# Two more load slots before the attention's window part, the attended rows stored by pairs of heads, and softmax steps moved by quarter tiles

## Chip, cores, metric

One Trainium2 chip, all 8 NeuronCores. Each core runs the same program on its own 64 of the 512 tokens and reads every weight itself. The time is the device time of the slowest core, in microseconds (us), taken as the median of several executions.

## The reference, cut to what matters

One layer of a decoder, float32, 512 tokens of width 2048:

```
u = RMSNorm(x)
q,k,v,gate,a | sq,sk,sv = u @ W_in            # two groups of heads
A = gated linear attention(q,k,v,a), 4 heads of 256, then RMSNorm per head, times silu(gate)
B = softmax(sq sk^T / 8, window 128, one sink logit per head) sv, 16 heads of 64
h = x + concat(A, B) @ W_out
h = h + (silu(causal_conv3(RMSNorm(h) @ W_gate)) * (RMSNorm(h) @ W_up)) @ W_down   # width 5632
y = RMSNorm(h)
```

## The kernel before

The weights come in *tiles* of 1 MB (128 partitions x 2048 float32: four k-tiles of 128 rows, 512 columns). There are 188 tiles, numbered 0 to 187, and their order is the program. Tiles 0 to 3 are the keys of group A, 4 to 7 (half size) the keys and values of group B, 8 to 15 the queries of group B, 16 to 19 and 20 to 27 the queries and the gate of group A. Tiles 28 to 31 (`W_XT`) are not weights but the tokens of the window: TensorE weights them with A's scores and so makes the *attended rows*, which ScalarE and VectorE write as a high and a low part (`attended_hi`, L803; `attended_lo`, L1128). Tiles 32 to 39 (`W_GV`, four for heads 0 and 1, four for heads 2 and 3) turn the attended rows into A's output, 40 to 55 (`W_WO`) are `W_out`, and 56 to 187 are eleven blocks of the feed-forward part (gate, up and down, four tiles each).

Most tiles are multiplied at float32 accuracy by splitting: ScalarE copies a rounded high part (`split_hi`, L700), VectorE subtracts for the low part (`split_lo`, L973), and TensorE does three products (`three`, L1309 to L1311). From tile 48 on whole tiles are split, before it halves (two of the four k-tiles).

SBUF is full, so the landing places of the loads are a ring of *slots* of 1 MB that is written out by hand. `HOLDS` gives every slot its first and last tile: seven `own` slots from the start to the end, and others on memory that is idle for a while or from some tile on (`W_ROPE` = 33, `W_DECAY` = 34, `W_SUMS` = 37, `W_QUERY` = 39, `W_SCORED` = 42, `W_LATE` = 51, ...). Each load takes the slot, among those open to its tile, that was filled longest ago. SyncE issues all loads in order (L535 to L556). For each it waits until the tile that was in the slot has been multiplied (`slots_used`), or, for the first load into a slot, for the event in `wait_place` that ends the memory's former use; a load that waits holds up all loads behind it. One queue serves them.

| loads | slot before, and what frees it |
|---|---|
| tiles 31, 32 | own6 (tile 22), own0 (tile 23) |
| 33, 34 | rope (queries of B done), decay (`qe_ready`) |
| 35, 36, 37 | own1 (24), own2 (25), sums (`e_key`, `e_query`) |
| 38 to 41 | own3 (26), query (27), own4 (29), own5 (30) |
| 42, 43, 44 | scored (31), own6 (31), own0 (32) |
| 49, 51, 52 | sums (37), late0 and late1 (39) |
| 62, 63, 64 | own2 (48), sums (49), own3 (50) |

The order of the small work around the tiles is also written out by hand, in *steps* s = 4 x tile + k-tile. At step s each engine does the splits due and, ahead of or after them, the other work whose constant equals s. For group B's softmax, once for each of two groups of 8 heads: TensorE makes scores (`S_SCORES`), VectorE adds the mask and takes maxima in two halves (`S_MAX`), ScalarE exponentials in two halves (`S_EXP`), TensorE turns the rows of probabilities (`S_PT`, L1322) and ScalarE copies them out (`swa_pT`, L785), TensorE multiplies them with the values (`S_PV`, L1497), VectorE scales the result into `mix` (`swa_out`, L1094), TensorE turns `mix` (`S_MIXS`) and ScalarE and VectorE split it (`mix_swa_hi`, `mix_swa_lo`), which tile 48 (first group) and tile 52 (second group) wait for. For group A: `S_GATED` (GpSimd's `gla_rstd`, L639, VectorE's `gla_gated`, L1142) and `S_MIXG` (TensorE turns it). Each engine is strictly in order, so what is written ahead of a wait must be done first.

## Time and profile before

| | us |
|---|---|
| three runs | 660.75, 662.5, 683.96 |
| median | 662.5 |
| profiled execution | 664.21 |
| its span on the slowest core, core 7 | 662.4 |
| spans of the eight cores | 654.1 to 662.4 |
| TensorE busy on core 7 | 597.6 (90%) |
| VectorE, ScalarE, GpSimd busy | 385.9, 343.3, 98.3 |
| bytes moved on core 7 | 201.96 MB, mean 305 GB/s |

The busy time of TensorE is the time in which some matmul was under way. The DMA share is the mean busy share of the core's 16 DMA engines: near 1.0 the loads are limited by their rate, below it by the slots. All rows below are of core 7.

### The profile page before, as it was taken

The page shows a single profiled execution, that of the slowest core. Times are in us where ns is not written, and L with a number is a line of the kernel's source. Part 1 is how long each engine was busy: PE and PEld are TensorE (multiplying, and loading weights), DVE is VectorE, ACT ScalarE, POOL GpSimd, SP SyncE. Part 2 cuts the span into 40 slices and gives each one's busy share as a digit, 9 for nine tenths or more (in the row PEclk, how much of TensorE's full clock was granted, in tenths as well). Part 3 has the DMA queues.
Part 4 walks back from the last instruction along what each step waited for, and adds up shares of the span by engine and source line. Part 5 has one row for each costly group of instructions (what it writes and reads, how often), then busy time and mean ns, then how long its engine had stood idle before and what let it go on. Part 6 is the DMA issues. An engine that isn't in the chain of part 4 may idle for free.

```text
span 662.4 us, 6555 instructions; the slowest of 8 cores (654.1 to 662.4 us)
## 1 busy us (share of the span) xinstructions
PE 597.6 (90%) x2488; PEld 365.5 (55%) x2488; DVE 385.9 (58%) x449; ACT 343.3 (52%) x399; POOL 98.3 (15%) x78
## 2 busy tenths in 40 slices
PE   2899999999999989999998989898988897988783
PEld 1688943344998555464655555555554535454462
DVE  0797423014687977736566666564746648272794
ACT  1762214323669585645555555463735536271664
POOL 1384034740001000200101010101010100001012
PEclk9899999999999999999999999898999999899897
DMA  8973499859689999999999999999999999999991
GB/s 126 330 284 139 180 291 329 332 195 307 260 292 337 323 336 338 336 345 339 347 327 327 338 348 345 339 320 346 338 349 342 324 345 338 346 343 337 334 306 36
DMA packets 28864, 201.96 MB, mean 305 GB/s; under 512 B 3294, under 2 KB 3550, under 8 KB 4894
## 3 DMA queue, kind: packets, MB, share of 16 engines
q1 hardware_dynamic: 28496, 200.07, 89.4%
q0 software_dynamic: 256, 1.20, 1.1%
q8 instruction: 20, 0.33, 0.2%
q10 hardware_dynamic: 80, 0.26, 0.2%
q14 instruction: 12, 0.10, 0.1%
HBM read 201.00 MB, written 0.52 MB: 304 GB/s over the span
## 4 chain that ended last, share of the span: by engine, by line
PE 58%; DMA 23%; ACT 7%; DVE 6%; issue 4%; POOL 1%; SPq 0%; POOLq 0%; ACTq 0%
PE ps L1410 16%; DMA raw_own<-ws 8%; PE ps L1428 6%; DMA raw_decay<-ws 6%; PE ps L1309 5%; PE ps L1310 5%; PE ps L1311 5%; DMA raw_turned<-ws 5%; DMA raw_sums<-ws 5%; PE ps L1420 4%; PE ps L1358 4%; PE ps L1370 4%; PE ps L1364 2%; DVE low_own L973 2%; ACT whi_extra L700 2%
## 5 line engine op out<-in xcount | busy, mean ns | idle before, releaser
L973 DVE TENSOR_TENSOR low_own<-raw_own,whi 128x1024 fp32r<-128x1024 f32 (+2 forms) x46 | 64.0, 1406 | 43.7 <-ACT whi L700 43.6
L700 ACT ACTIVATE whi<-raw_own 128x1024 fp32r<-128x1024 f32 (+2 forms) x46 | 53.1, 1165 | 45.8 <-PE ps L1311 24.3
L653 POOL TENSOR_TENSOR silu<-silu,rstd_bcast 128x256 f32<-128x256 f32 x11 | 23.0, 2093 | 338.3 <-ACT silu L863 338.3
L1410 PE MATMUL ps<-raw_own,query_rows 128*66 128x512 f32 x160 | 72.6, 602 | 0.0
L1309 PE MATMUL ps<-uT_hi,whi 128*128 128x512 f32 (+1 forms) x96 | 35.8, 373 | 15.9 <-DVE low_own L973 15.9
L1410 PEld LDWEIGHTS ps<-raw_own,query_rows 128*66 128x66 f32 x160 | 22.4, 142 | 44.3 <-issue 43.9
L973 DVE TENSOR_TENSOR low_own<-raw_own,whi_extra 128x2048 fp32r<-128x2048 f32 (+1 forms) x19 | 41.3, 2177 | 8.6 <-ACT whi_extra L700 8.6
L1428 PE MATMUL ps<-whi,hiddenT 128*128 128x512 f32 x88 | 38.4, 436 | 3.0 <-DVE hiddenT L1218 3.0
L1420 PE MATMUL ps<-whi,ub 128*128 128x512 f32 x88 | 37.1, 421 | 0.7 <-DVE low_late L973 0.4
L700 ACT ACTIVATE whi_extra<-raw_own 128x2048 fp32r<-128x2048 f32 (+1 forms) x19 | 34.3, 1812 | 3.0 <-DMA raw_own<-ws 3.0
L1311 PE MATMUL ps<-uT_lo,whi 128*128 128x512 f32 (+1 forms) x96 | 35.4, 369 | 0.0
L1420 PE MATMUL ps<-whi_last,ub 128*128 128x512 f32 x44 | 20.0, 455 | 14.1 <-DVE low_own L973 7.1
L973 DVE TENSOR_TENSOR low_own<-raw_own,whi_last 128x2048 fp32r<-128x2048 f32 (+1 forms) x15 | 29.9, 2002 | 4.8 <-ACT whi_last L700 4.8
L1420 PE MATMUL ps<-low_own,ub 128*128 128x512 f32 x80 | 32.6, 407 | 0.0
L1309 PEld LDWEIGHTS ps<-uT_hi,whi 128*128 128x128 f32 x96 | 18.8, 196 | 20.5 <-DVE low_own L973 16.7
L848 ACT ACTIVATE up_rows<-ps 128x512 f32<-128x512 f32 x11 | 6.5, 595 | 43.9 <-PE ps L1420 43.9
L1310 PE MATMUL ps<-uT_hi,low_own 128*128 128x512 f32 (+1 forms) x80 | 29.2, 366 | 0.0
L700 ACT ACTIVATE whi_last<-raw_own 128x2048 fp32r<-128x2048 f32 (+1 forms) x15 | 25.0, 1678 | 7.2 <-DMA raw_own<-ws 5.0
L981 DVE SCALAR_TENSOR_TENSOR uT_lo<-raw_own,params,uT_hi 128x512 fp32r<-128x512 f32 x16 | 19.1, 1223 | 16.3 <-ACT uT_hi L712 16.3
L1428 PE MATMUL ps<-low_own,hiddenT 128*128 128x512 f32 x72 | 28.1, 390 | 0.0
L973 DVE TENSOR_TENSOR low_mixed<-raw_mixed,whi 128x2048 fp32r<-128x2048 f32 x6 | 13.8, 2292 | 24.6 <-ACT whi L700 24.5
L973 DVE TENSOR_TENSOR low_decay<-raw_decay,whi 128x2048 fp32r<-128x2048 f32 (+1 forms) x7 | 13.9, 1986 | 19.5 <-ACT whi L700 19.4
(357 smaller groups left out, 1435.7 us busy)
## 6 DMA issues: line engine op xcount, KB each, us to landing
raw_own<-ws SPq DMA_DIRECT2D x87, 1024.0 KB, 18.7
raw_late<-ws SPq DMA_DIRECT2D x18, 1024.0 KB, 31.2
raw_decay<-ws SPq DMA_DIRECT2D x11, 1024.0 KB, 24.5
raw_sums<-ws SPq DMA_DIRECT2D x10, 1024.0 KB, 23.3
raw_scored<-ws SPq DMA_DIRECT2D x10, 1024.0 KB, 27.5
raw_keys<-ws SPq DMA_DIRECT2D x9, 1024.0 KB, 29.5
raw_gated<-ws SPq DMA_DIRECT2D x9, 1024.0 KB, 30.1
raw_mixed<-ws SPq DMA_DIRECT2D x8, 1024.0 KB, 32.1
```

Of the source, the lines that this page charges most:

```text
L653: pool.tensor_tensor(sg[:, :, :], sg[:, :, :], rB2[:, 0:OWN].rearrange("p (o t) -> p o t", o=1) .broadcast_to([P, 4, OWN]), ALU.mult).then ...
L700: act.activation(piece(whi, p), piece(raw, p), ACT.Copy).then_inc(hi_done, 1)
L973: dve.tensor_tensor(piece(low, p), piece(raw, p), piece(whi, p).bitcast(F32), ALU.subtract).then_inc(lo_done, 1)
L981: dve.scalar_tensor_tensor(out=ulo[:, kt, :], in0=chunk[:, WT * c:WT * c + WT], scalar=par[:, R_ATTN + kt:R_ATTN + kt + 1], in1=uhi[:, kt, ...
L1309: pe.matmul(dst, a[0], b[0], start=first, stop=False, skip_group_check=True)
L1310: pe.matmul(dst, a[1], b[0], start=False, stop=False, skip_group_check=True)
L1311: return pe.matmul(dst, a[0], b[1], start=False, stop=last, skip_group_check=True)
L1358: ins = pe.matmul(ps[7 - g][0:Q, :], uf[:, kt, :], unsplit(w, c), start=kt == 0, stop=kt == KT - 1, skip_group_check=True)
L1370: ins = pe.matmul(ps[5 - g][0:Q, :], uf[:, kt, :], unsplit(w, c), start=kt == 0, stop=kt == KT - 1, skip_group_check=True)
L1410: ins = pe.matmul(ps[0][0:Q, :], uf[:, kt, :], unsplit(w, c), start=first, stop=last, skip_group_check=True)
L1420: ins = pe.matmul(ps[1][:, :], ub[:, kt, :], part, start=first and n == 0, stop=last and n == 1, skip_group_check=True)
L1428: ins = pe.matmul(ps[4 + j][:, :], hT[:, b % 2, c, :], part, start=b == 0 and c == 0 and n == 0, stop=b == FB - 1 and c == QC - 1 and n == ...
```

## The change

- A slot `between` on the memory of `t1` (free once `ke_ready`, before the probabilities are written there) takes tile 31. A slot `mixing` on the memory of `mix` (free once B's queries have been turned, `sq_turned`) takes tile 36. VectorE's first maxima wait until tile 33 is used, its first write to `mix` until tile 36 is used.
- The attended rows are one buffer, ordered by pair of heads, then high or low, then k-tile. So the half of heads 0 and 1 is free after tile 35, and the slots `late0` and `late1` open from tile 49 instead of 51, and wait for tile 35 instead of tile 39. The writes L803 and L1128 now go to two stretches of 132 columns each.
- The first tiles of other slots move with it: sums stays at 37, rope 33 to 34, decay 34 to 35, query 39 to 41, scored 42 to 44, gated 56 to 55, mixed 68 to 64.
- Steps move by one to four quarter tiles: `S_GATED` 153, 163 to 151, 161; `S_PT` 156, 188 to 157, 190; `S_PV[1]` 191 to 195; `S_EXP[0][1]` 151 to 149; `S_MIXS[1]` 196 to 199. ScalarE's `swa_pT` stands at S_PT + 1, ahead of the splits of that step.

| loads | slot after, and what frees it |
|---|---|
| tiles 31, 32, 33 | between (`ke_ready`), own6 (22), own0 (23) |
| 34, 35, 36, 37 | rope, decay, mixing (`sq_turned`), sums |
| 38 to 41 | own1 (24), own2 (25), own3 (26), query (27) |
| 42, 43, 44, 45 | own4 (29), own5 (30), scored (31), own6 (32) |
| 48, 49, 50, 51 | decay (35), late0 and late1 (35), sums (37) |
| 53 to 56 | own2 (39), keys (39, scores of the second group), gated (`go_ready`, 2), own3 (40) |
| 62, 63, 64, 65 | decay (48), late0 (49), mixed (`mix_turned`, 4), late1 (50) |

```diff
--- before.py
+++ after.py
@@ -134,12 +134,17 @@
 
 
 BASE = 7
-W_EARLY, W_ROPE, W_DECAY, W_SUMS, W_QUERY, W_SCORED, W_LATE, W_KEYS, W_GATED, W_MIXED, W_TURNED = (
-    16, 33, 34, 37, 39, 42, 51, 54, 56, 68, 71)
+
+
+W_SCORES, W_MIX = 34, 37
+W_EARLY, W_BETWEEN, W_ROPE, W_DECAY, W_MIXING, W_SUMS, W_QUERY, W_SCORED, W_LATE, W_KEYS, W_GATED, W_MIXED, W_TURNED = (
+    16, 31, 34, 35, 36, 37, 41, 44, 49, 54, 55, 64, 71)
 HOLDS = {f"own{_r}": (0, NSLOT) for _r in range(BASE)}
 HOLDS["rows"] = 0, W_SQ + 4
 for _r in range(4):
     HOLDS[f"early{_r}"] = W_EARLY + _r, W_XT + 1
+HOLDS["between"] = W_BETWEEN, W_SCORES
+HOLDS["mixing"] = W_MIXING, W_MIX
 HOLDS["sums"] = W_SUMS, NSLOT
 HOLDS["decay"] = W_DECAY, NSLOT
 HOLDS["rope"] = W_ROPE, W_FFN - 6
@@ -181,10 +186,10 @@
 S_SOFTPLUS, S_SUMS, S_DECAY, S_SQOUT, S_SQT = (45, 46), 57, 70, (56, 61), 67
 S_KHI, S_QHI = 57, 96
 S_GQOUT, S_GQT, S_A = 79, 83, (90, 96)
-S_OSQ, S_GATED, S_MIXG = (146, 159), (153, 163), (158, 165)
-S_SCORES, S_PT, S_PV = (135, 161), (156, 188), (159, 191)
-S_MAX, S_EXP = ((136, 141), (169, 171)), ((142, 151), (171, 172))
-S_MIXS = (177, 196)
+S_OSQ, S_GATED, S_MIXG = (146, 159), (151, 161), (158, 165)
+S_SCORES, S_PT, S_PV = (135, 161), (157, 190), (159, 195)
+S_MAX, S_EXP = ((136, 141), (169, 171)), ((142, 149), (171, 172))
+S_MIXS = (177, 199)
 
 
 def build(nc, xw, xt, xq_in, pos, wsm, ws, wa_in, wau_in, par_in, cst_in, sinks, final_norm, out):
@@ -213,9 +218,10 @@
     uhi, o_u = place("uT_hi", [P, KT, WT], F32R)
     ulo, _ = place("uT_lo", [P, KT, WT], F32R)
 
-    xahi, _ = place("attended_hi", [P, KT, GH * Q], F32R, at=o_u)
-    xalo, o_xa = place("attended_lo", [P, KT, GH * Q], F32R, at=o_u + 4 * KT * GH * Q)
-    o_ahi = o_xa + 4 * KT * GH * Q
+
+    xa, o_xa = place("attended", [P, 2, 2, KT, 2 * Q], F32R, at=o_u)
+    o_ahi = o_xa + 8 * KT * GH * Q
+    assert 2 * SLOT <= 8 * KT * 2 * Q
     for n in range(2):
         ring_slot(f"late{n}", o_u + SLOT * n)
     for n in range(4):
@@ -253,6 +259,7 @@
     t2, o_t2 = place("t2", [P, GH, WT])
     ring_slot("sums", o_t2)
     prob, _ = place("prob", [Q, HB, KEYS], at=o_t)
+    ring_slot("between", o_t)
     xq, _ = place("h", [Q, DM], at=o_t)
     sqb, _ = place("x_squares", [P, QC * WT], at=o_t2)
     acc, _ = place("square_sums", [P, WT], at=o_ke)
@@ -273,6 +280,7 @@
     assert o_f + 16 * Q <= o_ke + 48 * DK - SLOT
     mix, o_m = place("mix", [Q, DM])
     ring_slot("rows", o_m)
+    ring_slot("mixing", o_m)
     ring_slot("mixed", o_m)
     sqrow, _ = place("sq_rows", [Q, SH * HD], at=o_m)
     ysh, _ = place("y_low", [OWN, DM], at=o_m)
@@ -484,6 +492,12 @@
             if slot.startswith("early"):
 
                 slots_used(sp, W_SQ)
+            elif slot == "between":
+
+                sp.wait_ge(ke_ready, 1)
+            elif slot == "mixing":
+
+                sp.wait_ge(sq_turned, 2)
             elif slot == "sums":
 
                 sp.wait_ge(e_key, 1)
@@ -502,7 +516,7 @@
                 slots_used(sp, W_GV)
             elif slot in ("late0", "late1"):
 
-                slots_used(sp, W_WIDE)
+                slots_used(sp, W_GV + 4)
             elif slot == "keys":
 
                 slots_used(sp, W_WIDE)
@@ -800,7 +814,7 @@
             slots_used(act, W_XT + j + 1)
             for i in range(QC):
                 kt = QC * j + i
-                act.activation(xahi[:, kt, :], attended(j, i), ACT.Copy, scale=par[:, R_ATTN + kt:R_ATTN + kt + 1]).then_inc(xa_hi, 1)
+                act.activation(xa[:, :, 0, kt, :], attended(j, i).rearrange("p (g q) -> p g q", g=2), ACT.Copy, scale=par[:, R_ATTN + kt:R_ATTN + kt + 1]).then_inc(xa_hi, 1)
 
         def mix_swa_hi(g):
             act.wait_ge(mix_turned, 3 + g)
@@ -889,6 +903,9 @@
                     gla_squares(g)
                 if s == S_MIXG[g] + 1:
                     mix_gla_hi(g)
+            for i in range(2):
+                if s == S_PT[i] + 1:
+                    swa_pT(i)
             for q in splits_at(s):
                 split_hi(q)
             if s == 4 * W_SM + 2:
@@ -929,8 +946,6 @@
                         swa_exp(i, half)
                 if s == S_EXP[i][1]:
                     swa_sink(i)
-                if s == S_PT[i]:
-                    swa_pT(i)
             for n in range(4):
                 if s == 4 * (W_FFN - 2 + n):
                     u2_split_hi(n)
@@ -1068,6 +1083,7 @@
             dve.wait_ge(sc_done, i + 1)
             if i == 0:
                 dve.wait_ge(ke_ready, 1)
+                slots_used(dve, W_SCORES)
             else:
                 dve.wait_ge(p_turned, i)
             for j in range(HB // 2 * half, HB // 2 * half + HB // 2):
@@ -1125,8 +1141,9 @@
             for i in range(QC):
                 kt = QC * j + i
                 dve.wait_ge(xa_hi, kt + 1)
-                dve.scalar_tensor_tensor(out=xalo[:, kt, :], in0=attended(j, i), scalar=par[:, R_ATTN + kt:R_ATTN + kt + 1],
-                                         in1=xahi[:, kt, :].bitcast(F32), op0=ALU.mult, op1=ALU.subtract).then_inc(xa_lo, 1)
+                dve.scalar_tensor_tensor(out=xa[:, :, 1, kt, :], in0=attended(j, i).rearrange("p (g q) -> p g q", g=2),
+                                         scalar=par[:, R_ATTN + kt:R_ATTN + kt + 1], in1=xa[:, :, 0, kt, :].bitcast(F32),
+                                         op0=ALU.mult, op1=ALU.subtract).then_inc(xa_lo, 1)
 
         def gla_ms(g):
             dve.wait_ge(o_sq, 2 * g + 2)
@@ -1138,6 +1155,7 @@
             dve.wait_ge(gg_free, g + 1)
             if g == 0:
                 dve.wait_ge(sq_turned, 2)
+                slots_used(dve, W_MIX)
             for h in (2 * g, 2 * g + 1):
                 ins = dve.scalar_tensor_tensor(out=mix[:, DV * h:DV * h + DV], in0=gla_out(h), scalar=g_rs[:, h:h + 1],
                                                in1=gsil[:, DV * h:DV * h + DV], op0=ALU.mult, op1=ALU.mult)
@@ -1387,7 +1405,8 @@
                         pe.wait_ge(xa_lo, max(kt + 1, QC * 3))
                     for n in range(2):
                         h = 2 * g + n
-                        ins = three(gla_out(h), (xahi[:, kt, Q * h:Q * h + Q], xalo[:, kt, Q * h:Q * h + Q]),
+                        rows = slice(Q * n, Q * n + Q)
+                        ins = three(gla_out(h), (xa[:, g, 0, kt, rows], xa[:, g, 1, kt, rows]),
                                     weight(w, c, DV * n, DV), kt == 0 and n == 0, kt == KT - 1)
                 elif w < W_FFN:
```

## Rows read from the trace of the kernel before

**Rows 1.** Span and mean granted TensorE clock of the slowest core.

```profile
core 7: 662.4 us, clock 0.978
```

**Rows 2.** Stages: length, busy PE, PEld, DVE, ACT, POOL, clock, DMA share, GB/s.

```profile
134.00:150.00 16.00, 16.00 (x66) 7.79 (x65) 2.57 (x5) 5.42 (x8) 5.62 (x5) 1.00 0.66 219
170.00:190.00 20.00, 20.00 (x169) 20.00 (x168) 14.77 (x24) 13.42 (x24) 0.00 (x0) 1.00 0.61 212
200.00:450.00 250.00, 238.79 (x1021) 141.55 (x1018) 165.31 (x181) 151.22 (x185) 18.63 (x13) 0.99 1.00 337
450.00:647.00 197.00, 170.57 (x590) 97.82 (x589) 117.13 (x118) 99.27 (x90) 13.80 (x7) 0.97 0.99 336
```

**Rows 3.** SyncE's timeline: start, length, issues of loads in a row.

```profile
134.58 9.18 SPq L552 DMA_DIRECT2D raw_own<-xt  x3
...
173.95 6.13 SPq L556 DMA_DIRECT2D raw_own<-ws  x2
185.55 0.33 SPq L556 DMA_DIRECT2D raw_scored<-ws  x1
...
252.34 0.33 SPq L556 DMA_DIRECT2D raw_sums<-ws  x1
```

**Rows 4.** Single DMA issues at 134.6, 179.8, 249.3, 252.3, 610.4: size, us to landing.

```profile
raw_own<-xt SPq DMA_DIRECT2D x1, 1024.0 KB, 4.9
...
raw_own<-ws SPq DMA_DIRECT2D x1, 1024.0 KB, 6.5
...
raw_own<-ws SPq DMA_DIRECT2D x1, 1024.0 KB, 7.3
...
raw_sums<-ws SPq DMA_DIRECT2D x1, 1024.0 KB, 7.2
...
raw_decay<-ws SPq DMA_DIRECT2D x1, 1024.0 KB, 37.1
```

**Rows 5.** TensorE's timeline, tiles 39 to 48: operations that followed idle time.

```profile
208.58 1.22 PE L1322 MATMUL ps<-consts,prob 66*128 66x66 f32 x16 [0.83 <-ACT prob L773]
211.67 0.46 PE L1322 MATMUL ps<-consts,mix 66*128 66x66 f32 x4 [0.46 <-DVE mix L1142]
...
222.00 0.46 PE L1322 MATMUL ps<-consts,mix 66*128 66x66 f32 x4 [0.90 <-DVE mix L1142]
...
239.51 1.19 PE L1322 MATMUL ps<-consts,prob 66*128 66x66 f32 x16 [0.61 <-DVE mixT L1099]
244.41 2.13 PE L1497 MATMUL ps<-sv,pT 128*66 128x64 f32 x32 [1.63 <-ACT pT L785]
```

**Rows 6.** ScalarE's timeline in the same stretch.

```profile
205.52 1.04 ACT L700 ACTIVATE whi<-raw_own 128x1024 fp32r<-128x1024 f32 x1
...
211.37 1.20 ACT L785 ACTIVATE pT<-ps 128x264 f32<-128x264 f32 x4
...
230.59 0.51 ACT L773 ACTIVATE prob<-prob,swa_negmax 66x256 f32<-66x256 f32 x1 [3.91 <-DVE swa_negmax L1080]
```

**Rows 7.** VectorE's timeline in the same stretch.

```profile
219.94 1.21 DVE L973 TENSOR_TENSOR low_own<-raw_own,whi 128x1024 fp32r<-128x1024 f32 x1
...
247.41 2.28 DVE L973 TENSOR_TENSOR low_late<-raw_late,whi_last 128x2048 fp32r<-128x2048 f32 x1
```

**Rows 8.** Writes of attended rows and of `mixT` on ScalarE: count, ns min/median/max, first and last start.

```profile
L803 ACT ACTIVATE attended_hi<-ps,params x16: 465/478/492, 169.2 to 187.7; 128x264 fp32r<-128x264 f32 x16
...
L827 ACT ACTIVATE mixT<-ps,params x4: 365/372/374, 212.5 to 222.8; 128x132 fp32r<-128x132 f32 x4
```

**Rows 9.** One stretch, 165 to 170, on core 6 and on core 7.

```profile
165.00:170.00 5.00, 5.00 (x44) 5.00 (x43) 3.33 (x6) 3.40 (x6) 0.00 (x0) 1.00 0.61 174
...
165.00:170.00 5.00, 5.00 (x43) 5.00 (x43) 2.77 (x3) 2.85 (x5) 0.00 (x0) 1.00 0.98 406
```

**Rows 10.** The last feed-forward block on core 7, columns as in group 2.

```profile
622.00:628.00 6.00, 5.19 (x19) 4.23 (x20) 4.99 (x4) 3.84 (x4) 0.00 (x0) 0.72 1.01 337
628.00:646.00 18.00, 15.25 (x69) 11.81 (x68) 15.66 (x19) 12.79 (x16) 2.81 (x2) 1.00 0.92 307
```

## The prediction, made before the changed kernel was built

> **What bounds the kernel now.** I read the spans first, then the busy time by stages, then the issues of the loads, then the waits of TensorE where the change reschedules. Core 7 is the slowest, 662.4 us at a mean granted clock of 0.978 [rows 1]; the profiled execution took 664.21 us, 1.8 more than that span and 1.7 over the median of 662.5. A gain is worked out against the 664.2 and then taken off the median.
>
> The stages show two regimes [rows 2]. From 200 to 647 us the DMA share is 0.99 to 1.00 at 336 to 337 GB/s, which is 3.11 us for a load of 1.049 MB. The last load, tile 187, is issued at 610.4 and lands 37.1 later, at 647.5 [rows 4], and 14.9 us of closing work follow. TensorE is busy 238.8 of 250 us from 200 to 450, but only 170.6 of 197 after that: there it waits 26 us for what the loads bring. So the end is: the moment from which the queue never runs dry, plus the loads left at 3.11 us each, plus the closing work. Earlier the queue does run dry, though TensorE is fully busy: the share is 0.66 from 134 to 150 (5.4 us lost) and 0.61 from 170 to 190 (7.8 us lost) [rows 2]. SyncE is waiting there for slots: three issues spread over 134.6 to 143.4, then two at 174.0 and 179.8 and the next at 185.6 [rows 3]. **These 13.2 us are what an extra slot can win; how much of them stays won depends on the next place where slots run short.**
>
> That place is tiles 62 and 63. A load issued into a queue that had run dry landed after 4.9 us (at 134.6) and 6.5 us (at 179.8) [rows 4]. The loads of tiles 62 and 63, issued at 249.3 and 252.3, the moments at which tiles 48 and 49 were used, landed after 7.3 and 7.2 us [rows 3, 4]: the backlog in front of them was worth only 0.7 to 2.4 us. If loads arrive earlier than that while TensorE frees those slots as late as now, the queue simply waits for the slot.
>
> **The change part by part: the slots.** `between` is free long before its load is issued, so tile 31 follows tile 30 at once, at about 138.6 instead of 143.4 (the third issue of the first row of [rows 3]). Tile 32 then takes own6 at 143.4 and tile 33 own0, one tile later; 34 to 37 follow without a wait, `mixing` among them; tiles 40 and 41 take slots freed by tiles 26 and 27, before the 174.0 and 179.8 at which they are issued now. Tiles 42 and 43 take these two moments, and tile 44 takes 185.6. Landings by hand: tile 30, the middle issue of the three, lands about 5.7 (between 4.9 and 6.5) after 138.3, near 144, and eleven loads back to back at 3.11 give 178.2 for tile 41, against 179.8 + 6.5 = 186.3 now: 8.1 us earlier. Tile 43 comes at about 186 and tile 44 at 185.6 + 6.5 = 192.1. Without the idle time in it the queue is then some 6 us ahead. The new reach of late0 and late1 (tiles 49 and 50 follow tile 35, not 37 and 38) keeps it ahead through tiles 49 to 53. From there each issue again hangs on a tile being used, and the lead is cut to what tiles 62 and 63 allow.
>
> **TensorE's own waits.** They are 0.83, 0.46, 0.90, 0.61 and 1.63, 4.43 us in all [rows 5]. Step by step:
> - First turn of probabilities (0.83). The second half of the exponentials now precedes the split at 205.52 [rows 6], so it ends about 1 us sooner, and TensorE comes a quarter tile later (0.7: tile 48's four quarters fill 246.5, the end of the last row of [rows 5], to 249.3). The 0.83 goes. The next, 0.46 for the gated rows, goes for the most part, since VectorE does them before the split that it did first. But ScalarE has no idle time here, and does the same operations ahead of its copy of the turned rows, so this still ends at 211.37 + 1.20 = 212.57 [rows 6]. The value products started at 212.84 before (211.67 + 0.46 + 0.7). Won: **0.2**, not 1.3. The rest becomes a wait on that copy.
> - Second gated rows (0.90). VectorE now does them before the split at 219.94 that took 1.2 us [rows 7], so they end about 1.0 us earlier. Won: **0.8**. The maxima, hence the exponentials at 230.59 [rows 6], follow some 0.9 earlier.
> - Second turn (0.61, for `mix_swa_lo`). TensorE comes two quarters (1.4) later. Won: **0.6**. Tile 47 is used 1.6 earlier.
> - Second value products (1.63). They stand behind tile 48 now. The copy that they wait for ends at 244.4 - 0.9 = 243.5. TensorE finishes tile 48 (four quarters of 0.7) at 241.2 + 2.8 = 244.0, and does not wait. Won: **1.6**. Tile 48 is used at 244.0 instead of 249.3, **5.3 earlier**, since it also no longer has the 2.1 us of products [rows 5] ahead of it; tile 49 at 248.8, **3.5 earlier**.
> - A new wait: VectorE's `swa_out` of the second group is now behind the 2.28 us split at 247.41 [rows 7]. Moved by 0.9 and a little for ScalarE's copy it ends near 249.0, and the turn that stands at tile 49's end waits 0.2 for it. Queued behind that turn is tile 50. TensorE is 3.1 us ahead after that. ScalarE's copy of the turned rows and then the split of tile 53 follow it; that split has 4 us to spare.
>
> **The sum.** Tile 62: 7.3 - 6.5 + 5.3 = 6.1 of room. Tile 63: 7.2 - 6.5 + 3.5 = **4.2**; with the other price of a load into a dry queue, 4.9, it is 5.8. Tile 64 waits for the turn at 249.4 and tile 65 for tile 50, both with more room than tile 63. So the queue keeps 4.2 us of the 13.2. I take 6.5 because it was measured on a weight load of the same stage. TensorE's 3.1 us lead is not the limit later, as its 26 us of waits after 450 show. 664.2 - 4.2 = 660.0; off the median, **658.3**.
>
> The Trainium skill (DMA: Bandwidth & Descriptors, section "Anatomy of one DMA") puts a DMA at about 2.0 us fixed plus its bytes over 436 GB/s, an estimate of 4.4 us for one load; by that tile 63 would leave 6.3 us. The trace, with 4.9 and 6.5, does not show so low a price.
>
> **Parts that cost nothing.** L803 and L1128 write two stretches of 132 columns. The same kind of write, L827 with stretches of 66, takes 372 ns for 132 columns, L803 478 ns for 264 [rows 8]. Bounds: nothing, or 0.27 more each (twice 372). VectorE and ScalarE are busy 14.8 and 13.4 of 20 us there [rows 2], and four of them per tile of 5.8 us add 1.1: hidden; without that cover it would be 4.3 in all. SyncE's new waits (`ke_ready`, `sq_turned`, `go_ready` for tile 55) end before their turn. The waits added on VectorE are for tiles 33 and 36, used before it gets there. The load of `h` follows the second turn, as before.
>
> **Rivals.**
> 1. *The stalls move instead of going.* ScalarE and VectorE, not the position of TensorE's step, decide when probabilities and mixed rows are ready, and tile 49 comes no earlier. Then tile 63 leaves 0.7 to 2.4, and the time is **661.7**. For it: the first stall is worth 0.2 of 1.3. Against it: ScalarE idles 3.91 ahead of the second exponentials [rows 6].
> 2. *The other core of the pair already uses the gaps.* From 165 to 170 core 7 moved 406 GB/s while core 6 moved 174 [rows 9]. If a core's gap speeds the other, filling it gives each only about half, 2.1 us: **660.4**. Against it: both sit well below their later 336 in the same stages [rows 2]. The Trainium skill (HBM Reference, section "Specifications (TRN2)") says that the two cores of a domain share its bandwidth and that one alone goes well above its share; by that rule this rival gets its chance, and [rows 9] agree with it.
> 3. *Nothing comes through.* Another slot in the ring is short by as much as now: **662.5**.
> 4. *More is kept.* A dry queue costs 4.9, and tiles 62 to 64 come earlier than worked out: 6 to 7 us, **656**.
> 5. *Slower: the clock in the last block.* The mean granted clock was 0.72 from 622 to 628, that is the lower level (1.2 GHz) for 3.4 of the 6 us, and 1.00 from 628 to 646 [rows 10]. Earlier loads shift the waits of TensorE in this block, and with them such stretches. If the lower level held from 628 to the last tile, TensorE's 15.3 us of work there would take twice as long; less the 2.8 us of waits and the 4.2 won, the end is 8.3 later, **670.8**. It decides once the lower level eats more than 7 us, some 14 us of stretch. For it: such a stretch lies just ahead. Against it: it lasted 3.4 us.
>
> **How the numbers follow.** Forecast 0.60 (its own range 656.5 to 659.5), rival 1 0.15, rival 2 0.08, rival 3 0.07, rival 4 0.06, rival 5 0.04. The range reaches over rivals 1 to 3 with the 1.7 by which runs differ in part, and down to the 5.8: **655.5 to 663**. About 2% (13 us) is what a measurement of this kernel can tell from no change; no case but an extreme of rival 5 gets there: faster 0.01, same 0.98, slower 0.01.
>
> **What would show it.** Right: a DMA share near 1.0 from 138 to 165, dry time from 180 to 192 and briefly near 244 and 250; issue of tile 63 near 248.8; the value products of the second group without a wait; TensorE's waits from 205 to 250 at about 1.2 instead of 4.4; the last load landing about 4 us earlier with the closing work unchanged. Wrong: tile 49 used no earlier (rival 1), a rate below 336 GB/s after 200 (rival 2), or lower clock after 628 (rival 5).

## The result, and the profile after

The changed kernel took 0.9943 of the time before, 95% interval [0.9926, 0.996]: 3.8 us less (2.7 to 4.9) than 662.5, where 4.2 less was forecast. Its median was 657.89 us. The interval compares undisturbed executions only; more than half of those of the kernel before in this measurement had one die slowed, so the plain medians (683.28 and 657.89) don't compare. Measured again later (e5_same, below), the ratio was 0.995 [0.9931, 0.9968].

The profiled execution took 657.89 us as well, with a span of 656.1 on core 7 (before: 664.21 and 662.4 [rows 1]). All profile lines are of core 7 where nothing else is said. First the clocks:

```profile
core 7: 656.1 us, clock 0.933
die 0 (median of its cores): 650.8 us, clock 0.976
die 1 (median of its cores): 652.8 us, clock 0.929
```

Die 1 had a clearly lower clock than die 0, and was only 2.0 us longer. The stages, with the columns of [rows 2]:

```profile
131.26:147.26 16.00, 16.00 (x66) 7.79 (x65) 2.57 (x5) 5.42 (x8) 5.62 (x5) 1.00 0.82 251
138.00:165.00 27.00, 27.00 (x122) 14.88 (x121) 10.53 (x12) 12.32 (x16) 2.85 (x2) 1.00 0.99 330
167.26:187.26 20.00, 20.00 (x169) 20.00 (x168) 14.76 (x24) 13.42 (x24) 0.00 (x0) 1.00 0.79 283
187.26:197.26 10.00, 10.00 (x87) 10.00 (x86) 9.57 (x25) 6.67 (x8) 0.00 (x0) 1.00 0.98 316
...
216.00:221.00 5.00, 4.43 (x22) 2.23 (x19) 4.40 (x6) 2.64 (x5) 1.95 (x1) 1.00 0.72 262
243.00:248.00 5.00, 5.00 (x45) 3.63 (x44) 4.97 (x6) 2.76 (x4) 0.00 (x0) 1.00 0.98 238
...
200.00:450.00 250.00, 241.50 (x990) 141.80 (x989) 162.79 (x180) 147.17 (x177) 22.39 (x13) 0.95 0.99 335
450.00:641.00 191.00, 181.16 (x597) 107.37 (x596) 118.13 (x118) 99.59 (x90) 13.79 (x7) 0.88 0.99 335
```

This core reached tile 29's load 2.7 us earlier than before (131.84 against 134.58 [rows 3]), before the changed part of the kernel, so moments are compared from that load's issue, and the stretches 131.26 to 147.26 and 167.26 to 187.26 are those of [rows 2] moved by 2.74. The two dry stretches, 5.4 and 7.8 us, have become 2.9 (16 x 0.18) and 4.2 us (20 x 0.21), with 0.2 more in the 10 us behind them. From 138 to 165 the share is 0.99, as forecast. From 200 on it is 0.99 at 335 GB/s, close to before, but with two short gaps. One was forecast: from 243 to 248, ahead of tile 63's landing, only 238 GB/s moved. The other was not: from 216 to 221, behind the issue of tile 54, the share is 0.72 on this core. Beside [rows 3] and [rows 4], the issues (the last three are tiles 54, 62 and 63), and then the size and the time to landing of tiles 54, 63 and 187:

```profile
131.84 4.01 SPq L566 DMA_DIRECT2D raw_own<-xt  x2
135.90 0.43 SPq L566 DMA_DIRECT2D raw_between<-xt  x1
...
146.36 0.58 SPq L570 DMA_DIRECT2D raw_mixing<-ws  x1
...
171.21 6.13 SPq L570 DMA_DIRECT2D raw_own<-ws  x2
182.81 0.33 SPq L570 DMA_DIRECT2D raw_scored<-ws  x1
...
215.88 0.33 SPq L570 DMA_DIRECT2D raw_keys<-ws  x1
...
242.66 0.33 SPq L570 DMA_DIRECT2D raw_decay<-ws  x1
247.40 0.33 SPq L570 DMA_DIRECT2D raw_late<-ws  x1
```

```profile
raw_keys<-ws SPq DMA_DIRECT2D x1, 1024.0 KB, 6.9
...
raw_late<-ws SPq DMA_DIRECT2D x1, 1024.0 KB, 6.6
...
raw_own<-ws SPq DMA_DIRECT2D x1, 1024.0 KB, 37.4
```

Tile 31 follows tile 30 at once, and tile 36 takes `mixing` without a stop. The issues of tiles 42 and 43 begin at 171.2 and end in one at 177.0, 39.4 and 45.2 us after tile 29: the moments at which tiles 40 and 41 were issued before (174.0 and 179.8 less 134.6 [rows 3]), as forecast, and the queue runs dry again from there. Short waits in the queue, under 7 us, now stand at tile 63 (6.6), as forecast, and at tile 54 (6.9), which was not.

The waits of TensorE, to be set beside [rows 5]:

```profile
208.04 0.47 PE L1340 MATMUL ps<-consts,mix 66*128 66x66 f32 x4 [0.53 <-DVE mix L1160]
...
209.93 2.13 PE L1516 MATMUL ps<-sv,pT 128*66 128x64 f32 x32 [0.72 <-ACT pT L799]
212.33 0.41 PE L1327 MATMUL ps<-whi,mixT 128*66 128x512 f32 x1 [0.26 <-DVE mixT L1167]
...
218.91 0.47 PE L1340 MATMUL ps<-consts,mix 66*128 66x66 f32 x4 [0.35 <-DVE mix L1160]
...
221.80 0.42 PE L1327 MATMUL ps<-whi_extra,mixT 128*66 128x512 f32 x1 [1.02 <-DVE mixT L1167]
...
238.00 1.16 PE L1340 MATMUL ps<-consts,prob 66*128 66x66 f32 x16
```

The second turn of probabilities (238.00) and the second value products have lost their waits. But the sum is 2.88 us, not 1.2: the first half has five short waits where it had three, 2.88 against 2.19. Who is late is seen on VectorE and GpSimd:

```profile
212.77 2.35 DVE L988 TENSOR_TENSOR low_own<-raw_own,whi_extra 128x1024 fp32r<-128x1024 f32 x2
215.04 2.35 DVE L988 TENSOR_TENSOR low_own<-raw_own,whi_last 128x1024 fp32r<-128x1024 f32 x2
217.99 0.87 DVE L1160 SCALAR_TENSOR_TENSOR mix<-ps,gla_rstd,gla_gate 66x256 f32<-66x256 f32 x2 [0.60 <-POOL gla_rstd L653]
218.78 2.35 DVE L988 TENSOR_TENSOR low_scored<-raw_scored,whi 128x1024 fp32r<-128x1024 f32 x2
221.05 0.61 DVE L1167 SCALAR_TENSOR_TENSOR mixT<-ps,params,mixT 128x132 fp32r<-128x132 f32 x2
```

```profile
212.33 5.62 POOL L653 TENSOR_TENSOR gla_rstd<-gla_ms,mhalf 66x2 f32<-66x2 f32 x1 [7.34 <-DVE gla_ms L1151]
```

Tile 42's first product (TensorE, 221.80) waits for `mix_gla_lo`, the `mixT` write that begins at 221.05. VectorE does both splits at 218.78 before it. In the kernel before, with one split and the gated rows ahead of it, the same write was just in time:

```profile
223.17 0.62 DVE L1149 SCALAR_TENSOR_TENSOR mixT<-ps,params,mixT 128x132 fp32r<-128x132 f32 x2
```

GpSimd's small root took 5.62 us, under the splits from 212.77 on, and VectorE then stood 0.60 us for it. The writes of attended rows cost nothing more, 478 ns as in [rows 8]:

```profile
L817 ACT ACTIVATE attended<-ps,params x16: 463/478/491, 166.4 to 184.9; 128x264 fp32r<-128x264 f32 x16
```

### The profile page after: what moved, and what is told of

It reads as the page before. It is cut to its first block, busy times and chain, and to the rows that moved or that the text cites. A ratio compares the mean times of both kernels' runs of the same rounds, so it can differ in the third digit from the quotient of the medians.

```text
span 656.1 us, 6556 instructions; the slowest of 8 cores (649.1 to 656.1 us)
## 1 busy us (share of the span) xinstructions
PE 613.9 (94%) x2488; PEld 378.2 (58%) x2488; DVE 385.4 (59%) x449; ACT 342.1 (52%) x399; POOL 102.1 (16%) x78
## 4 chain that ended last, share of the span: by engine, by line
PE 72%; DMA 8%; DVE 7%; ACT 5%; issue 5%; POOL 1%; SPq 0%; POOLq 0%; ACTq 0%; DVEq 0%
PE ps L1429 24%; DMA raw_own<-ws 8%; PE ps L1447 7%; PE ps L1327 7%; PE ps L1328 7%; PE ps L1329 7%; PE ps L1439 5%; PE ps L1376 4%; PE ps L1388 4%; ACT whi_extra L714 2%; DVE conv L1219 2%; PE ps L1382 2%; ACT conv L870 2%; DVE low_own L988 1%; PE ps L1558 1%
## 5 line engine op out<-in xcount | busy, mean ns | idle before, releaser
L988 DVE TENSOR_TENSOR low_own<-raw_own,whi 128x2048 fp32r<-128x2048 f32 (+2 forms) x58 | 95.7, 1662 | 53.6 <-ACT whi L714 53.2
L714 ACT ACTIVATE whi<-raw_own 128x2048 fp32r<-128x2048 f32 (+2 forms) x58 | 79.0, 1377 | 40.6 <-PE ps L1329 21.4
L1429 PE MATMUL ps<-raw_own,query_rows 128*66 128x512 f32 x160 | 77.6, 634 | 0.0
L1447 PE MATMUL ps<-whi,hiddenT 128*128 128x512 f32 x88 | 42.1, 479 | 1.3 <-DVE hiddenT L1236 1.3
L860 ACT ACTIVATE gate_rows<-ps 66x512 f32<-66x512 f32 x11 | 6.5, 593 | 61.9 <-PE ps L1429 61.9
L1209 DVE TENSOR_TENSOR gateT<-ps,rstd_bcast 128x256 f32<-128x256 f32 x11 | 4.7, 424 | 55.5 <-PE ps L1340 55.5
L1447 PE MATMUL ps<-low_own,hiddenT 128*128 128x512 f32 x80 | 33.7, 421 | 0.0
L988 DVE TENSOR_TENSOR low_mixed<-raw_mixed,whi 128x2048 fp32r<-128x2048 f32 x5 | 11.5, 2292 | 22.9 <-ACT whi L714 22.9
L1376 PE MATMUL ps<-raw_own,query_rows 128*66 128x512 f32 x56 | 24.8, 594 | 0.0
L1388 PE MATMUL ps<-raw_own,query_rows 128*66 128x512 f32 x56 | 24.7, 592 | 0.0
L1429 PE MATMUL ps<-raw_late,query_rows 128*66 128x512 f32 x48 | 23.1, 628 | 0.0
```

The costliest lines, as they stand in the source:

```text
L714: act.activation(piece(whi, p), piece(raw, p), ACT.Copy).then_inc(hi_done, 1)
L988: dve.tensor_tensor(piece(low, p), piece(raw, p), piece(whi, p).bitcast(F32), ALU.subtract).then_inc(lo_done, 1)
L1376: ins = pe.matmul(ps[7 - g][0:Q, :], uf[:, kt, :], unsplit(w, c), start=kt == 0, stop=kt == KT - 1, skip_group_check=True)
L1388: ins = pe.matmul(ps[5 - g][0:Q, :], uf[:, kt, :], unsplit(w, c), start=kt == 0, stop=kt == KT - 1, skip_group_check=True)
L1429: ins = pe.matmul(ps[0][0:Q, :], uf[:, kt, :], unsplit(w, c), start=first, stop=last, skip_group_check=True)
L1447: ins = pe.matmul(ps[4 + j][:, :], hT[:, b % 2, c, :], part, start=b == 0 and c == 0 and n == 0, stop=b == FB - 1 and c == QC - 1 and n == ...
```

## The experiments

All ran in 5 rounds against the kernel before. The table is read from the traces: for each core the moment in which tile 50 has been used and the one in which tile 63 has landed, both from the issue of tile 29 (median of the 8 cores, us), and the wait of tiles 54 and 63 between issue and landing. e1 to e4 ran on one chip, e5 to e8 on a second and e9 to e11 on a third; each ratio is against the kernel before on the same chip.

| kernel | ratio, 95% interval | tile 50 used | tile 63 landed | waits, 54 / 63 |
|---|---|---|---|---|
| before | 1 | 120.5 | 125.1 | 9.7 / 7.3 |
| changed | 0.9943 [0.9926, 0.996] | 118.6 | 122.5 | 6.9 / 6.9 |
| e1_slots | 0.9981 [0.996, 1.0001] | 120.6 | 124.7 | 7.3 / 6.9 |
| e2_steps | 1.002 [0.9988, 1.0051] | 118.5 | 127.0 | 10.2 / 11.5 |
| e3_hold63 | 0.9973 [0.9948, 0.9997] | 118.6 | 124.6 | 6.8 / 5.9 |
| e4_hold80 | 0.994 [0.9916, 0.9964] | 118.6 | 122.7 | 7.0 / 7.2 |
| e5_same | 0.995 [0.9931, 0.9968] | 118.6 | 122.4 | 6.5 / 6.8 |
| e6_gated | 0.9945 [0.9924, 0.9966] | 117.7 | 122.1 | 6.7 / 7.4 |
| e7_nobetween | 0.9954 [0.9932, 0.9976] | 118.5 | 123.0 | 8.0 / 7.4 |
| e8_lateonly | 1.0014 [0.9997, 1.0031] | 118.6 | 126.1 | 12.1 / 10.5 |
| e9_second | 0.9961 [0.9942, 0.9979] | 118.3 | 122.6 | 6.6 / 7.3 |
| e10_first | 1.0009 [0.9995, 1.0023] | 120.7 | 124.9 | 6.8 / 6.9 |
| e11_hold54 | 0.9999 [0.998, 1.0017] | 118.6 | 126.5 | 5.8 / 10.9 |

The ratio follows the landing of tile 63: over the 12 kernels besides the one before, a straight line through ratio x 660 against that landing has a slope of 1.0 us per us (correlation 0.94). The largest distance from it is 1.5 us (e10_first, whose interval reaches 0.9 us to either side), the others are 0.9 at most. It doesn't follow the use of tile 50: e2_steps has the changed kernel's 118.5 and gains nothing.

**e1_slots and e2_steps: one half of the change each.** e1_slots has the new slots and the new order of the attended rows with the steps of before; e2_steps the reverse.

```diff
 e1_slots, from the changed kernel
-S_OSQ, S_GATED, S_MIXG = (146, 159), (151, 161), (158, 165)
-S_SCORES, S_PT, S_PV = (135, 161), (157, 190), (159, 195)
-S_MAX, S_EXP = ((136, 141), (169, 171)), ((142, 149), (171, 172))
-S_MIXS = (177, 199)
+S_OSQ, S_GATED, S_MIXG = (146, 159), (153, 163), (158, 165)
+S_SCORES, S_PT, S_PV = (135, 161), (156, 188), (159, 191)
+S_MAX, S_EXP = ((136, 141), (169, 171)), ((142, 151), (171, 172))
+S_MIXS = (177, 196)
 (swa_pT at S_PT, behind the splits; e2_steps: before's kernel with the four "-" lines and swa_pT as changed)
```

Expected of e1_slots:

> The changed kernel with its new slots and attended rows by pairs, but every step (S_ constants, place of swa_pT) as before. Theory (room at tiles 62 and 63): TensorE's stalls of tiles 39 to 48 stay at 4.4 us, tile 49 is used no earlier against tile 29 than before, so only 0.7 to 2.4 us of the recovered dry time survive: ratio 0.9965 to 0.999. Rival A (slots alone bring the gain, steps are incidental): ratio 0.994 as for the whole change. Rival B (they matter nowhere): 1.000.

Expected of e2_steps:

> The kernel before with the new steps alone, its slots and buffers as before. Theory: TensorE is 2.0 us earlier at tile 50, but the dry time of the DMA queue before 190 us stays, and the queue was not dry at tiles 62 and 63, so the end hardly moves: ratio 0.999 to 1.000. Rival (TensorE's own time sets the end): about 2 us, ratio 0.997.

With the slots alone, tile 44 lands at 56.3, as early as in the changed kernel (56.5; before 63.5), and the lead is gone at tile 63, which finds a queue nearly dry. Two issues of core 7, tiles 62 and 63 (size, us to landing):

```profile
raw_decay<-ws SPq DMA_DIRECT2D x1, 1024.0 KB, 4.9
...
raw_late<-ws SPq DMA_DIRECT2D x1, 1024.0 KB, 6.4
```

With the steps alone, TensorE is 2.0 us ahead, and tile 63 has 11.7 us of queue before it that the lead doesn't shorten:

```profile
raw_sums<-ws SPq DMA_DIRECT2D x1, 1024.0 KB, 11.7
```

Against the trace of the kernel before, its tile 63 lands 1.9 us later; why is not known. So 1.3 us less and 1.3 us more, neither told apart from nothing, and 3.8 less together. Each half removes a limit that the other one hides.

**e3_hold63 and e4_hold80: is it tile 63?** One load waits until a later tile is used: tile 63 for tile 50 instead of 49 (3.0 us later), or, as a control, tile 80 for tile 65 (4.4 us later, where the queue is deep).

```diff
             to = raw[RING[d]]
+            if (kind, n) == ("w", 63):
+                slots_used(sp, 51)
 (e4_hold80: ("w", 80) and 66; e11_hold54, below: ("w", 54) and 42)
```

Expected of e3_hold63:

> The changed kernel with the load of tile 63 held until tile 50 is used instead of tile 49, 3.0 us later. Theory: the queue is dry at this place, so the delay goes through to the end: about 2.5 to 3 us slower than the changed kernel, ratio to the kernel before 0.998 to 0.999. Rival (the queue has a backlog there, or TensorE sets the end): no difference from the changed kernel, 0.994.

Expected of e4_hold80:

> Control: the changed kernel with the load of tile 80 held until tile 65 is used, 4.3 us later than in the changed kernel. Theory: the load was issued 15 us before it landed, so the backlog hides the delay: ratio to the kernel before 0.994, as the changed kernel. Rival (any held load costs its delay): 4 us slower, ratio 1.000.

Against e4_hold80 on the same chip, e3_hold63 is 2.2 us longer (0.0033 of 660), and its tile 63 lands 1.9 us later. The two intervals in the table overlap; the executions behind them, compared directly, differ by 2.4 us on the mean, 1.1 to 3.7 at 95%. Delaying tile 80 by more costs nothing that can be seen. The held load landed after 5.9 us (median of the cores; 7.0 on core 7) and 4.9 after tile 62, where a queue with backlog brings one every 3.11. So it had run dry, and 5.9 is the price of a load at this place, between the 4.9 and the 6.5 of [rows 4].

**e6_gated, beside e5_same: the first half mended.** The mean of squares goes ahead of the work on `mix`, so that GpSimd's root begins before the splits. VectorE does the second gated rows between the splits of tiles 42 and 43, and TensorE turns them two quarters earlier. e5_same is the changed kernel once more.

```diff
-S_OSQ, S_GATED, S_MIXG = (146, 159), (151, 161), (158, 165)
+S_OSQ, S_GATED, S_MIXG = (146, 159), (151, 160), (158, 163)
 ...
-            for q in splits_at(s):
+            for n, q in enumerate(splits_at(s)):
+                if s == S_GATED[1] and n == 2:
+                    gla_gated(1)
                 split_lo(q)
 (gla_ms(g) is called ahead of mix_swa_lo(g) and mix_gla_lo(g), and the
  old call of gla_gated stays for g = 0 alone)
```

Expected of e5_same:

> The changed kernel itself once more, as the yardstick for the three runs beside it on the same chip: ratio 0.994 to the kernel before.

Expected of e6_gated:

> The changed kernel with three moves for the second pair of gated rows: VectorE's mean of squares ahead of the first pair's low part, so that GpSimd's root comes before the four splits of tiles 42 and 43; the gated rows between the splits of tiles 42 and 43; TensorE's turn of them a half tile earlier (step 163). Theory: GpSimd's root takes about 0.7 instead of 5.6 us, tile 42 no longer waits 1.0 us for the low part of these rows, TensorE is 1.0 to 1.4 us earlier from tile 42 to tile 49, and since tile 63's load is the tight place, all of that reaches the end: ratio 0.992. Rival (the chain of the second softmax on VectorE and ScalarE eats it, or another load is tight): ratio 0.994, no difference from the changed kernel.

VectorE of e6_gated on core 7, and the second root of GpSimd on its slowest core, core 4:

```profile
207.34 2.35 DVE L988 TENSOR_TENSOR low_own<-raw_own,whi_extra 128x1024 fp32r<-128x1024 f32 x2
209.61 0.86 DVE L1160 SCALAR_TENSOR_TENSOR mix<-ps,gla_rstd,gla_gate 66x256 f32<-66x256 f32 x2
...
213.80 0.61 DVE L1167 SCALAR_TENSOR_TENSOR mixT<-ps,params,mixT 128x132 fp32r<-128x132 f32 x2
```

```profile
208.61 0.71 POOL L653 TENSOR_TENSOR gla_rstd<-gla_ms,mhalf 66x2 f32<-66x2 f32 x1 [6.81 <-DVE gla_ms L1151]
```

The root takes 0.71 us again, the gated rows wait for nothing, and `mixT` comes after one split of tile 44. TensorE uses tile 43 1.7 us earlier than in e5_same and tile 50 0.9 earlier. That was expected to shorten the kernel, and it didn't by anything that can be told: 0.9945 against 0.995. Among the versions tried none beats the changed kernel by more than its interval. The wait of tile 63 grew from 6.8 to 7.4 instead. The loads ahead of it were no earlier: tile 54 is issued at 84.1 in both kernels and lands at 90.9 (e5_same 90.6). Its slot, `keys`, is free when the second group's scores are done, at step 161 of TensorE, ahead of the turn that e6_gated moved (step 163).

**e11_hold54: is tile 54 tight too?** Its load waits until tile 41 is used, 4.9 us more.

> The changed kernel with the load of tile 54 held until tile 41 is used, about 4.9 us later. Theory: from there to tile 63 the queue has only some 2 us of dry time left to give, so about 3 us remain at the end: ratio 0.998 to 0.999. Rival (only tile 63's load is tight): no difference, 0.994.

The ratio rises to 0.9999: nothing of the gain is left. Tile 54 lands 4.2 us later than in e5_same (94.8 against 90.6) and tile 63 4.1 later (126.5 against 122.4), after a wait of 10.9: the queue at 63 has filled up, and the whole delay passes through. That tile 63 alone is tight is refuted. The slack at tile 54 was about 0.7 us (4.9 - 4.2).

**e7_nobetween and e8_lateonly: which slots.** e7_nobetween takes `between` away; e8_lateonly takes `mixing` away as well and keeps the attended rows by pairs, late0 and late1 from tile 49, and the steps.

```diff
-HOLDS["between"] = W_BETWEEN, W_SCORES
-            elif slot == "between":
-                sp.wait_ge(ke_ready, 1)
 e8_lateonly besides:
-HOLDS["mixing"] = W_MIXING, W_MIX
-            elif slot == "mixing":
-                sp.wait_ge(sq_turned, 2)
```

Expected of e7_nobetween:

> The changed kernel without the slot on t1 (between); tile 31 and those after it take the own slots, each freed one tile later. Theory: tiles 36 to 43 land 3 to 4.6 us later than in the changed kernel, but the loss shrinks with every place at which the queue is short of slots anyway and is gone at tile 63: ratio 0.994 to 0.995, as the changed kernel. Rival (each new slot carries its share of the gain): 1.3 us or more slower, ratio 0.996 to 0.997.

Expected of e8_lateonly:

> The changed kernel without both new slots (between and mixing), but with the attended rows by pairs, the earlier late slots and all new steps. Theory: the load of tile 40 lands 10 us later than in the changed kernel, that of tile 44 6.6, that of tile 63 2.8, and 2.8 us remain at the end: ratio 0.998. Rival (the dry time lost before 190 us counts in full): 6 us or more slower, ratio 1.003.

Core 0 of the changed kernel, then of e7_nobetween, then of e8_lateonly, with the columns of [rows 2]; the last but one is the DMA share:

```profile
127.00:150.00 23.00, 23.00 (x79) 9.88 (x78) 7.09 (x10) 8.68 (x12) 4.59 (x4) 1.00 0.91 295
...
165.00:175.00 10.00, 10.00 (x85) 10.00 (x84) 6.59 (x11) 6.55 (x12) 0.00 (x0) 1.00 0.96 310
```

```profile
127.00:150.00 23.00, 23.00 (x82) 10.04 (x81) 7.37 (x10) 8.68 (x12) 6.15 (x5) 1.00 0.59 212
...
165.00:175.00 10.00, 10.00 (x85) 10.00 (x84) 6.51 (x10) 5.97 (x10) 0.00 (x0) 1.00 1.01 360
```

```profile
127.00:150.00 23.00, 23.00 (x82) 10.04 (x81) 7.37 (x10) 8.68 (x12) 5.74 (x5) 1.00 0.72 222
...
165.00:175.00 10.00, 10.00 (x85) 10.00 (x85) 6.52 (x9) 5.97 (x12) 0.00 (x0) 1.00 0.56 191
```

Tile 29's load is issued at 126.5, 128.1 and 127.7 in these three. Without `between`, this core's queue is emptier from 127 to 150 (0.59 against 0.91) and full later (1.01). Over all cores tile 40 is 4.6 us late, tile 54 1.5, tile 63 0.6, and the ratio is 0.3 us above that of e5_same, not resolved: the slot wins early time that tile 54 throws away again. Without `mixing` too, the queue has dry time from 165 to 175 (0.56), the lateness is still 5.5 us at tile 54 and 3.7 at tile 63, and 4.2 us come back onto the time (0.0064 of 660), more than the 2.8 that were expected. So with `between` gone `mixing` is worth 4.0 us (0.006 of 660), and `between` beside `mixing` nothing that can be told. Taking `mixing` away with `between` in place was not tried.

**e9_second and e10_first: which steps.** Both have all new slots. e9_second keeps the moves of the second softmax group alone (turn 190, products 195, mix turn 199, that copy ahead of the splits), e10_first those of the first group and of the gated rows alone.

```diff
 e9_second
+S_OSQ, S_GATED, S_MIXG = (146, 159), (153, 163), (158, 165)
+S_SCORES, S_PT, S_PV = (135, 161), (156, 190), (159, 195)
+S_MAX, S_EXP = ((136, 141), (169, 171)), ((142, 151), (171, 172))
 e10_first
+S_SCORES, S_PT, S_PV = (135, 161), (157, 188), (159, 191)
+S_MIXS = (177, 196)
```

Expected of e9_second:

> The changed kernel with only the moves of the second softmax (S_PT[1], S_PV[1], S_MIXS[1] and the place of the second copy of turned rows); the gated rows, the first exponentials and the first turn stand as before. Theory: the moves of the first half bring nothing (tile 47 is used only 0.2 us earlier in the changed kernel than before), so TensorE reaches tile 50 some 2 us earlier than before here too, and the time is that of the changed kernel: ratio 0.994 to 0.995. Rival (each removed stall counts, as the prediction had it): half of TensorE's gain is gone, ratio 0.996 to 0.997.

Expected of e10_first:

> The changed kernel with only the moves of the first half (gated rows, first exponentials, first turn); the second softmax stands as before. Theory: TensorE reaches tile 50 at most 0.2 us earlier than before, tile 49 is used late again, and the tight place at tiles 62 and 63 takes the gain as it does with all steps old: ratio 0.997 to 0.998. Rival (as the prediction had it): 1.6 us of TensorE's 3.1 come from here, ratio 0.996 or less.

The times alone don't settle it: the interval of e9_second takes in both expectations. TensorE's waits do. In e9_second the first half has the three waits of the kernel before:

```profile
204.73 1.21 PE L1342 MATMUL ps<-consts,prob 66*128 66x66 f32 x16 [0.78 <-ACT prob L787]
207.82 0.47 PE L1342 MATMUL ps<-consts,mix 66*128 66x66 f32 x4 [0.47 <-DVE mix L1162]
...
218.15 0.46 PE L1342 MATMUL ps<-consts,mix 66*128 66x66 f32 x4 [0.91 <-DVE mix L1162]
```

In e10_first it has the five of the changed kernel (shown are the two for `mixT`), and the second half its old ones. The second root of GpSimd takes 5.62 us here too:

```profile
208.76 0.41 PE L1329 MATMUL ps<-whi,mixT 128*66 128x512 f32 x1 [0.27 <-DVE mixT L1169]
...
218.24 0.42 PE L1329 MATMUL ps<-whi_extra,mixT 128*66 128x512 f32 x1 [1.02 <-DVE mixT L1169]
...
238.30 2.13 PE L1518 MATMUL ps<-sv,pT 128*66 128x64 f32 x32 [1.61 <-ACT pT L799]
```

Tile 43 is used at 95.2 with the old first half (before: 95.1) and at 95.7 with the new one. Tile 50 comes 2.2 us earlier in e9_second, 0.2 later in e10_first. So the lead of TensorE is all from the second group; the first half's moves cost 0.5 at tile 43. e10_first was expected at 0.997 to 0.998 and gave 1.0009: with tile 63 landing as in e1_slots, it should have given that kernel's 0.9981, with which its interval just overlaps. Why it is longer stays open.

## Why the prediction was right or wrong

**The bound and the tight place: right, but one place short.** The time follows the landing of tile 63 (the table, and e3_hold63 against its control e4_hold80). Tile 54 is as tight (e11_hold54), which the prediction left out: it looked for the shortest waits in the trace before, where tile 54 still had 9.7 us. Those were backlog that the change itself takes away.

**The slots: right.** Tile 31 follows tile 30 at once; tile 40 lands 3.2 us and tile 44 7.0 us earlier. Of the 13.2 us, 5.9 are gone by 197 on core 7 (13.2 less 2.9, 4.2 and 0.2), where the prediction had the queue "some 6 us ahead". Of tile 44's 7.0 us, 4.3 are left when tile 54 lands (91.0 against 95.3) and 2.6 at tile 63.

**TensorE's waits: the step that failed is "second gated rows, won 0.8".** Its first term, 0.2, came to nothing. The first value products start 78.1 us after tile 29's issue in both kernels (209.93 - 131.84 and 212.68 - 134.58, where the prediction had worked out 212.84):

```profile
212.68 2.08 PE L1497 MATMUL ps<-sv,pT 128*66 128x64 f32 x32
```

The wait for the first gated rows did not go either (0.53 for 0.46), and the copy of the probabilities took the rest (0.72), as forecast. The second gated rows then lost 0.6 to 0.7 instead of winning 0.8. Their turn waits 0.35 instead of 0.90, but tile 40 waits 0.26 and tile 42 1.02 for `mixT`, and neither had such a wait before: 1.63 in all for 0.90. The prediction moved the gated rows ahead of a split and followed them only to the turn. What tile 42 needs is the split of the turned rows, `mixT`, and that now stood behind two splits of tile 44 instead of one. The root on GpSimd added 0.60 on VectorE. From there the steps hold again: the second turn wins 0.6 or a little more (tile 47 is 0.2 earlier, tile 43 was 0.6 later), tile 48 is 4.0 earlier, 3.8 better than tile 47 where the forecast had 3.7 (5.3 - 1.6), and tiles 49 and 50 are 2.3 and 1.9 earlier, with 3.5 and 3.1 forecast: short by 1.2, against 1.4 at tile 47 (0.2 for 1.6). e9_second and e10_first show the halves by themselves. The new wait of 0.2 at the end of tile 49 did not come.

**The sum: near the right number in part by luck.** Redone with what was measured, tile 63 had 7.3 of wait, 5.9 is the price in a dry queue, and tile 49 came 2.3 earlier: 3.7 of room instead of 4.2. Of this 1.0 was not used, as tile 63 still waits 6.9; that fits tile 54, which holds up the loads ahead of it (e11_hold54). That leaves 2.7; it lands 2.6 earlier. The measured 3.8 (2.7 to 4.9) is above that but holds it at its edge; e5_same gives 3.3 (2.1 to 4.6). So 6.5 for a dry queue was too high, the 3.5 too large, and tile 54 missing; the errors cancel in part, and the 1.1 us between 2.7 and 3.8 are not accounted for. The 13 us that the prediction took as the least that a measurement can tell were far too many: the interval here reaches 1.1 us to either side. The last load landed 4.9 us earlier on the mean of the cores in the profiled executions, 2.0 more than tile 63; but the time from tile 63 to the last load goes with the chip more than with the kernel (391.0 to 392.4 us in the four kernels of the first chip, 385.6 to 388.4 in all other traces), so the 2.0 can't be put down to the change. The closing work took 14.6 us (656.1 less 604.1 and 37.4), 14.9 before. By the Trainium skill (DMA: Bandwidth & Descriptors, "Anatomy of one DMA"), whose figures, a fit for DMAs that GpSimd issues, give an estimate of 4.4 us for one load, the room would have been 5.2. The 5.9 of e3_hold63 does not agree with that here, where SyncE issues the loads and all cores load at once.

**Parts that cost nothing: right.** The attended rows are written in 478 ns as before.

**The rivals.** *The stalls move instead of going* happened in the first half only, and took 1.2 of the 3.5. Its 661.7 is the low end of its own 0.7 to 2.4 us, which give 660.1 to 661.8; e1_slots, the kernel of that case, was 1.3 us faster than before. *Nothing comes through* and *more is kept* fall with the ratio; e6_gated, which has TensorE 0.9 us further ahead, shows why more is not kept. *The clock in the last block* falls, for a reason that the prediction didn't weigh. Its sign did come, a lower clock after 628:

```profile
628.00:641.00 13.00, 11.73 (x46) 9.20 (x46) 11.98 (x18) 7.32 (x9) 2.82 (x2) 0.89 0.86 266
```

Over all the time after 450 the mean granted clock of core 7 was 0.88, before 0.97 [rows 2]. TensorE was busy 181.2 of 191 us instead of 170.6 of 197, and the end came earlier all the same: the lower clock took its time from the waits for loads, and the last load was not later for it. *The other core of the pair* was not tried by itself. The rate after 200 is 335 GB/s, where before it was 336 to 337 and the sign was a rate below 336; but the short gaps at tiles 54 and 63 lie in it, and from tile 63 to the last load the changed kernel took no longer (386.4 us, 388.4 before). The gain doesn't have to be halved to come out either, so little speaks for it.

## What to carry to other kernels

A ring of buffers has a tight place wherever a load spends little more time in the queue than a load into an empty queue. Before more slots are added, work out which loads will be the next ones, with the backlog of today taken off. Slots and the work that frees them count only together: here each half alone won nothing sure, both together 3.8 us. And when a step is moved ahead of an engine's bulk work, follow the data to the last thing that waits for it, not to the first.

## What the runs showed of the hardware

GpSimd's root of two numbers on each of 66 partitions took 0.70 to 0.71 us where no split of VectorE ran beside it (e6_gated, second root). Where it ran beside splits, which read two operands in SBUF each, it ended 0.56 to 0.57 us after the last split of the row: it took 1.55 us with one split (first root of the changed kernel), 2.68 with two (first root of the kernel before, shown here), and 5.62 with four (212.33 to 217.95, splits to 217.39).

```profile
206.15 2.68 POOL L639 TENSOR_TENSOR gla_rstd<-gla_ms,mhalf 66x2 f32<-66x2 f32 x1 [58.16 <-DVE gla_ms L1134]
...
207.05 1.22 DVE L973 TENSOR_TENSOR low_own<-raw_own,whi 128x1024 fp32r<-128x1024 f32 x1
```

This holds on all 8 cores, and again in e10_first. The root of 5.62 us had begun 0.44 us ahead of its splits. In the kernel before, the second root began 0.57 us ahead of them and took 0.70. The Trainium skill (GPSIMD Engine Reference, "Specifications") says that GpSimd shares its SBUF interfaces with VectorE and contends with instructions that read two inputs from there. The trace agrees, with 4.9 us of it for one tiny operation. No run tells this sharing from another effect of the splits: what varies between the runs is how many of them fall beside the root.

In the changed kernel's profile die 1 had a clock lower by 0.047 (0.929 against 0.976), and its median core was only 2.0 us longer, less than the cores of one die differ among themselves (649.1 to 651.9 and 650.8 to 656.1). TensorE had 26 us of waits for loads after 450 to give up [rows 2].
